# Three RMS norms: the fourth residual ahead of the first rows, the second rows ahead of three columns

**Profile.** One profiled execution on the slowest core, in us unless ns is written; L12 is line 12 of the kernel. 1 busy time (PEld: TensorE's weight loads), 2 busy tenths in 40 slices (PEclk: granted clock), 3 DMA queues, 4 the chain that ended last, 5 costly groups with the idle time before them and its releaser, 6 DMA issues.

```text
span 2960.9 us, 52959 instructions
## 1 busy us (share of the span) xinstructions
PE 2927.6 (99%) x18318; PEld 2613.5 (88%) x18318; DVE 2265.5 (77%) x4250; ACT 1552.0 (52%) x2599; POOL 681.9 (23%) x514
## 2 busy tenths in 40 slices
PE   9999999999999999999999999999999999999998
PEld 8887888888788899899999988888799999988887
DVE  8886888788777789788868866667678887966666
ACT  5446543545554465555554454455655554445544
POOL 0020111001000000017787011110007777211110
PEclk9999999999999999999999999999999999999999
DMA  9773786876247653257775467786347766466775
GB/s 341 283 290 121 256 300 247 298 284 231 83 138 246 213 195 119 86 171 186 190 178 151 154 216 217 236 284 233 128 164 186 188 187 164 145 194 217 217 217 174
DMA packets 201302, 601.61 MB, mean 203 GB/s; under 512 B 53072, under 2 KB 85968, under 8 KB 173904
## 3 DMA queue, kind: packets, MB, share of 16 engines
q1 hardware_dynamic: 142176, 521.19, 52.1%
q0 software_dynamic: 58272, 75.66, 10.8%
q10 hardware_dynamic: 720, 3.00, 0.2%
HBM read 581.81 MB, written 17.96 MB: 203 GB/s over the span
## 4 chain that ended last, share of the span: by engine, by line
PE 88%; DVE 3%; ACT 2%; issue 0%; DMA 0%; DVEq 0%; SPq 0%; ACTq 0%
PE turn L397 48%; PE gather L397 39%; ACT arena L1637 1%; PE turn L1080 0%; ACT L1637 0%; ACT hT L1637 0%; ACT dense L1637 0%; DVE arena L2653 0%; DVE arena L2648 0%; DVE arena L2701 0%; ACT expert_src_high L1637 0%; DVE keyed L2320 0%; DVE arena L2668 0%; DVE arena L2317 0%; DMA ring<-stream 0%
## 5 line engine op out<-in xcount | busy, mean ns | idle before, releaser
L1637 ACT ACTIVATE dense<-ring 128x1024 fp32r<-128x1024 f32 x542 | 573.5, 1058 | 376.0 <-PE gather L397 349.2
L3020 DVE TENSOR_TENSOR ring_low<-ring,dense 128x1024 fp32r<-128x1024 f32 x542 | 660.6, 1220 | 123.7 <-ACT dense L1637 120.7
L397 PE MATMUL turn<-expert_src_high,ring_low 128*128 128x256 f32 x2600 | 725.8, 279 | 0.0
L3348 POOL DMA_INDIRECT gates<-ring x256 | 483.5, 1889 | 764.3 <-DVE ring L3124 628.6
L397 PE MATMUL turn<-expert_src_high,dense 128*128 128x256 f32 x2288 | 646.4, 283 | 4.4 <-DVE ring_low L3020 4.1
L397 PE MATMUL gather<-dense 128*128 128x512 f32 x2048 | 632.9, 390 | 4.7 <-DVE dense L3170 4.7
L397 PE MATMUL turn<-expert_src_low,dense 128*128 128x256 f32 x2288 | 637.1, 279 | 0.0
L397 PEld LDWEIGHTS turn<-expert_src_high,ring_low 128*128 128x128 f32 x2600 | 489.4, 188 | 0.0
L397 PE MATMUL turn<-rounded 128*128 128x512 f32 x1392 | 480.0, 390 | 0.6 <-DVE rounded L2461 0.6
L397 PEld LDWEIGHTS gather<-dense 128*128 128x128 f32 x2048 | 385.0, 188 | 85.1 <-issue 5.0
L397 PEld LDWEIGHTS turn<-expert_src_high,dense 128*128 128x128 f32 x2288 | 431.1, 188 | 5.1 <-ACT arena L1637 4.4
(11 more groups left out here) (316 smaller groups left out, 4153.9 us busy)
## 6 DMA issues: line engine op xcount, KB each, us to landing
ring<-tiles_in SPq DMA_DIRECT2D x544, 512.0 KB
ring<-stream SPq DMA_DIRECT2D x204, 1024.0 KB, 5.6
arena<-ada_in POOLq DMA_DIRECT2D x96, 512.0 KB, 4.9
gates<-keyed SPq DMA_DIRECT2D x16, 1024.0 KB, 7.9
ring<-gates POOLq DMA_DIRECT2D x128, 128.0 KB, 3.3
arena<-tables_in POOLq DMA_DIRECT2D x6, 1024.0 KB, 7.9
gates<-ring POOLq DMA_INDIRECT x256
arena<-keys_in SPq DMA_DIRECT2D x2, 1024.0 KB, 7.5
```

The costliest lines, as they stand in the source:

```text
L397: return nc.tensor.matmul(out, lhsT, rhs, start=start, stop=stop, skip_group_check=True)
L1637: return nc.scalar.activation(out, in_, func, **kw)
L3020: V.tensor_tensor(tile_words(t, ring_low).bitcast(R32), tile_words(t), tile_high[:, t % AHEAD, :], ALU.subtract).then_inc(S("tile_low"), 1)
L3348: pool.indirect_dma_start(gates_flat[l], bass.IndirectOffsetOnAxis(offsets[:, h, c:c + 1], 0), weights[:, 1, h, c:c + 1], None, bounds_che ...
```

**Timings so far.**

| what | value |
|---|---|
| time, median of 3 | 2961.56 us (2961.14 to 2961.77) |
| the profiled execution | 2962.59 us, its span 2960.9 us |
| TensorE busy | 2927.6 us, 99% |
| VectorE busy | 2265.5 us, 77% |
| ScalarE busy | 1552.0 us, 52% |
| TensorE in the chain that ended last | 88% of the span |
| VectorE, ScalarE in that chain | 3%, 2% |

**Reference program.**

```python
def rms_norm_2(x, gain):
    xf = x.astype(jnp.float32)
    inv = lax.rsqrt(jnp.mean(xf * xf, axis=-1, keepdims=True) + EPS)
    return (xf * inv).astype(x.dtype) * gain
...
    for i in range(DEPTH):
...
        h = rms_norm_2(x, norm_g[i, 0]) * (1.0 + sc1) + sh1
...
        x = x + g1 * y
        h = rms_norm_2(x, norm_g[i, 1]) * (1.0 + sc2) + sh2
        x = x + g2 * peer_ffn(h, peer_w_q[i], peer_keys[i], peer_u[i], peer_v[i])
    return rms_norm_2(x, final_g)
```

**Patch.** In `rms_norm` the fourth residual is added right after the first total, ahead of the first inverse and the first rows. In `rms_end` the second total comes first, then column 0 of the first tile, the second inverse and the second rows, and after them columns 1 to 3 of the first tile. TensorE's and ScalarE's programs are the same as before.

```diff
             def rms_end(i, after=None):
 
-                for k in range(3):
-                    evacuate_first(i, k)
                 rms_total(i, 1)
-                evacuate_first(i, 3)
+                evacuate_first(i, 0)
                 rms_invert(i, 1)
                 rms_rows(i, 1)
+                for k in range(1, 4):
+                    evacuate_first(i, k)
                 evacuate(i, after)
...
                 rms_total(i, 0)
+                residual(r, 3, ready)
                 rms_invert(i, 0)
                 rms_rows(i, 0)
-                residual(r, 3, ready)
                 rms_end(i, after)
```

**Outcome.** The kernel needs nearly the same time, 0.29% more.

The changed kernel takes 2970.14 us (median of 9 runs, 2966.71 to 2972.17) against 2961.37 us (9 runs, 2959.38 to 2962.97) for the kernel before: 8.8 us more, ratio 1.0029 with a 95% interval of 1.0020 to 1.0038. The profiled execution, at 2967.19 us with a span of 2965.5 us, is among the fastest of the nine, so its trace shows only part of the difference.

A forecast was written before the change was run, and what follows sets the result against it. TensorE, busy 99% of the span and running in program order, bounds the kernel. The transposes' shift of 5.0 us and one clock fall of 1.4 us make 6.4 us in all: 2968.0 us, range 2964.8 to 2971.5.

The forecast's parts named there:

- The transposes shift by 1.5, 1.2 and 2.35 us, 5.0 together: Three RMS norms: second transposes, 0.54 us after their rows before, would follow products of two columns, 2.6 to 3.0 us after.
- One term: Before the change, the second transposes were said to start 0.54 us after the second rows (2154.71 to 2155.25).
- The fourth residual costs 1.33 us and fills part of the wait for the root: VectorE, ahead of the first rows: costs 1.33 us, fills 0.93 us of waiting in the second norm.
- the exception that the prediction named: Second root comes earlier unless ScalarE stands behind its first column, which now waits for the later transposes; no size given.
- TensorE's idle spell grows to about 2 us, and one fall of its clock, partly hidden, adds 1.4 us: In each norm TensorE idles about 2 us; one fall to 1.2 GHz for about 3.4 us loses 1.7, partly hidden 1.4.
- The order's 5.0 us: Three norms: the second transposes shift by 1.5, 1.2 and 2.35 us, together 5.0.
- the one fall: TensorE's clock at half for about 3.4 us after an idle spell, partly hidden by ScalarE's columns: 1.4 us added.

**Why the prediction was right.**

The forecast was 2968.0 us, 6.4 us of loss; the kernel took 2970.14, 8.8 us more than before. The main cause of the measured outcome is that VectorE brings columns 1 to 3 of the first token tile only after the second rows (the scaled rows of the second token tile), while TensorE's program takes the products of these columns ahead of the transposes of those rows. At the third norm the transposes start 2.44 us after their rows, where they started 0.54 us after them. Over the three norms this order costs 4.67 us of the 8.8. The rest goes to TensorE's clock, which falls to half after the gaps that the order opens: with filler products in those gaps 3 to 4 us came back.

- *The transposes shift by 1.5, 1.2 and 2.35 us, 5.0 together.* Held. Measured from the first total (VectorE's sum for the first token tile, which the change leaves alone), they shift by 1.13, 1.32 and 2.22 us, 4.67 together. They start 2.44, 3.15 and 2.44 us after their rows, where 2.6 to 3.0 were forecast. One term does not follow from the row that was given for it: in the second norm the transposes stood 1.54 us behind their rows already before the change (2043.37 to 2044.91), not 0.54, after a wait of 1.36 us of TensorE that a DMA transfer ended; 1.2 comes out with 1.54 alone. With only the rows put ahead of the columns the kernel took 2973.18 us; with only the residual put ahead, 2963.12 us, its interval including no change; with the whole change and TensorE's transposes moved ahead of the products of columns 1 to 4, 2964.58 us.
- *The fourth residual costs 1.33 us and fills part of the wait for the root.* Held. VectorE's waits of 1.00 and 0.93 us in the first two norms are gone; the third had only 0.36 us to fill. The first rows were to come 0.7, 1.0 and 1.6 us later and come 0.48, 0.95 and 1.56 later. The residual's cost less these waits gives only 0.33, 0.40 and 0.97; the rest is a wait of VectorE for TensorE's last product, 0.15, 0.55 and 0.61 us, which the prediction did not name. The second rows come 0.77 and 0.29 us earlier and 0.32 later (forecast: 0.5, 0.3 and 0.3), although the exception that the prediction named came true in all three norms: ScalarE stands behind its first column, and VectorE waits 0.70 us for the second root. The residual's move alone shifts the second transposes by -0.24, -0.11 and +0.69 us.
- *TensorE's idle spell grows to about 2 us, and one fall of its clock, partly hidden, adds 1.4 us.* The mechanism was right; its parts were not. The spells before the products of column 1 are 1.55, 0.96 and 1.55 us. The one fall at a norm in the trace of the changed kernel, 3.4 us at half clock in the third norm, costs 0.89 us: the first product behind that norm comes 3.11 us later, and 2.22 of this is the shift of the transposes. What was too small is the number of falls. With fillers in the gaps of the changed kernel the time was 2967.60 us, 5.7 above the kernel before in place of 8.8, and every run's granted clock was 0.998 or 0.999 in place of 0.996 to 0.998; so the clock takes about 3 us, nearly 4 when the spans are compared. An estimate of the number: one fall takes 0.0006 from the mean clock (half of 3.4 us in 2968), and the changed kernel's mean clock lies 0.001 to 0.003 below the 0.999 that most runs of the kernel before have, so its runs hold some two to five falls more. That they lie in more than one of the three norms is not shown for the changed kernel; with only the rows put ahead, the trace shows falls in two of them. The profiled execution of it had as many falls, two, as that of the kernel before, so its span grew by only 4.6 us (2960.9 to 2965.5), and the rest shows only in the timed runs.

The sum came out low by 2.4 us because of the clock. The order's 5.0 us, the larger part of the forecast, was derived and held to 0.4 us; that the one fall was taken for more than it cost made up a little of the falls that were left out.

**What to carry to other kernels.**

Where one engine's program is a fixed order, what it can do next is set by the earliest thing in that order: finishing the rows sooner is worth nothing while the columns that stand ahead of them come later. Before two operations are swapped on one engine, lay them beside the order in which the consumer takes them. Here shifting both orders together took most of the loss back and gained nothing. A gap of TensorE of some 2 us can cost more than its length: with only the rows put ahead, a gap of 1.99 us was followed by 6.8 us at half clock, a loss of up to 3.4 us. One profiled execution may not show it, so compare the clocks of many runs too.

**What the runs showed of the hardware that had not been expected.**

The clock's fall is not fixed to a gap. In the kernel before, a wait of 2.04 us among the experts was followed by the half clock:

```profile
1543.97 0.35 PE L397 MATMUL turn<-expert_src_high,dense 128*128 128x256 f32 x1 [2.04 <-DVE ring_low L3020]
```

In the changed kernel the wait at the same place, of the same length, was not. The changed kernel's timeline and windows there:

```profile
1545.31 0.35 PE L397 MATMUL turn<-expert_src_high,dense 128*128 128x256 f32 x1 [2.04 <-DVE ring_low L3020]
```

```profile
1543.00:1545.00 2.00, 0.27 (x3) 0.07 (x1) 1.52 (x4) 1.96 (x5) 1.70 (x2) 1.00 0.68 152
...
1547.00:1549.00 2.00, 2.00 (x19) 2.00 (x18) 0.43 (x1) 0.59 (x2) 1.86 (x1) 1.00 0.20 0
```

Among the second experts it is the other way round: a wait of 2.04 us was followed by the half clock in the changed kernel (from 2462.7) and by none in the kernel before. And in the changed kernel the first norm has the same gap as the third, 1.55 us with 0.45 us busy in 2, without a fall.

The Trainium skill, in "TensorE: Matmul & The Clock Gate" (Part 1: The HAM clock gate, "What's actually happening"), says of the slow start of a kernel that it differs from run to run: the same kernel showed 6, 11 or 14 matmuls at the lower clock. The runs here show such a difference also for gaps inside a kernel: the nine times of the changed kernel spread over 5.5 us (2966.71 to 2972.17), with mean clocks of 0.998 in the three shortest and 0.996 in the four longest.
